# mLSTM half of the output projection between the attention heads, and layer norms worked tile by tile

**Profiler page.** One profiled execution on the slowest core, in us unless ns is written; L12 is line 12 of the kernel. 1 busy time (PEld: TensorE's weight loads), 2 busy tenths in 40 slices (PEclk: granted clock), 3 DMA queues, 4 the chain that ended last, 5 costly groups with the idle time before them and its releaser, 6 DMA issues.

```text
span 1582.7 us, 18718 instructions
## 1 busy us (share of the span) xinstructions
PE 1504.1 (95%) x7042; PEld 1236.9 (78%) x7042; DVE 1197.0 (76%) x1183; ACT 955.7 (60%) x792; POOL 18.6 (1%) x26
## 2 busy tenths in 40 slices
PE   7999899998999799999989999989999999999995
PEld 7767788877767688788868878868887887887883
DVE  4865644536865598888878889868888888888886
ACT  5354444336354477677757767757776776776773
POOL 1000000000000000000000000000000000000000
PEclk9987899998998699999999999999999999999998
DMA  9433555636333299999979989979999999998991
GB/s 349 155 107 107 177 173 191 196 97 211 107 107 107 91 359 375 343 326 372 345 261 370 378 298 365 387 274 315 378 344 323 375 357 318 370 379 298 367 382 46
DMA packets 171349, 430.50 MB, mean 272 GB/s; under 512 B 6721, under 2 KB 23105, under 8 KB 154993
## 3 DMA queue, kind: packets, MB, share of 16 engines
q1 hardware_dynamic: 170256, 423.22, 74.9%
q0 software_dynamic: 992, 5.93, 1.0%
HBM read 428.08 MB, written 1.05 MB: 271 GB/s over the span
## 4 chain that ended last, share of the span: by engine, by line
PE 92%; DVE 4%; ACT 2%; issue 1%; POOL 0%; DMA 0%; DVEq 0%; POOLq 0%
PE bank L530 25%; PE bank L532 25%; PE bank L531 25%; PE bank L517 3%; PE bank L753 2%; PE bank L827 2%; PE bank L857 2%; PE bank L564 1%; PE bank L565 1%; PE bank L566 1%; DVE x_tok L1159 1%; PE bank L506 0%; DVE work L1362 0%; DVE x_tok L1160 0%; DVE split L1168 0%
## 5 line engine op out<-in xcount | busy, mean ns | idle before, releaser
L1168 DVE TENSOR_TENSOR split<-ring,split 128x2048 fp32r<-128x2048 f32 (+1 forms) x397 | 899.1, 2272 | 247.4 <-ACT split L925 246.8
L925 ACT CAST split<-ring 128x2048 fp32r<-128x2048 f32 (+1 forms) x397 | 753.3, 1898 | 264.0 <-PE bank L532 264.0
L530 PE MATMUL bank<-split,xs 128*128 128x512 f32 (+3 forms) x1248 | 491.7, 394 | 15.8 <-issue 9.8
L532 PE MATMUL bank<-split,xs 128*128 128x512 f32 (+3 forms) x1248 | 481.5, 386 | 0.0
L531 PE MATMUL bank<-split,xs 128*128 128x512 f32 (+3 forms) x1248 | 481.4, 386 | 0.0
L530 PEld LDWEIGHTS bank<-split,xs 128*128 128x128 f32 x1248 | 238.4, 191 | 62.4 <-issue 15.4
L532 PEld LDWEIGHTS bank<-split,xs 128*128 128x128 f32 x1248 | 237.1, 190 | 45.5
L531 PEld LDWEIGHTS bank<-split,xs 128*128 128x128 f32 x1248 | 237.8, 191 | 43.0 <-issue 1.2
L530 PE MATMUL bank<-split,hs 128*128 128x512 f32 x536 | 210.6, 393 | 1.4 <-DVE hs L1422 1.4
L532 PE MATMUL bank<-split,hs 128*128 128x512 f32 x536 | 209.0, 390 | 0.0
L531 PE MATMUL bank<-split,hs 128*128 128x512 f32 x536 | 208.9, 390 | 0.0
(11 more groups left out here) (193 smaller groups left out, 940.0 us busy)
## 6 DMA issues: line engine op xcount, KB each, us to landing
ring<-moe_gate SPq DMA_DIRECT2D x112, 1024.0 KB, 7.1
ring<-moe_up SPq DMA_DIRECT2D x112, 1024.0 KB, 7.2
ring<-moe_down SPq DMA_DIRECT2D x112, 1024.0 KB, 6.8
ring<-w_in SPq DMA_DIRECT2D x16, 1024.0 KB, 8.3
ring<-ffn_gate SPq DMA_DIRECT2D x11, 1024.0 KB, 5.1
ring<-ffn_up SPq DMA_DIRECT2D x11, 1024.0 KB, 5.1
ring<-ffn_down SPq DMA_DIRECT2D x11, 1024.0 KB, 5.1
ring<-w_out SPq DMA_DIRECT2D x8, 1024.0 KB, 4.9
```

The source lines that it names most:

```text
L530: mm(o, ah, hi[:, kk, cols], start=first and kk == 0, stop=False)
L532: r = mm(o, al, hi[:, kk, cols], start=False, stop=last and kk == k - 1)
L925: copy(run.parts(i)[0], run.raw(i)[:, 0:k * n].rearrange("p (k n) -> p k n", k=k)).then_inc(hi_ok, 1)
L1168: tt(lo, run.raw(i)[:, 0:k * n].rearrange("p (k n) -> p k n", k=k), hi.bitcast(F32), ALU.subtract).then_inc(lo_ok, 1)
```

**Old kernel.**

| | before |
|---|---|
| Time, median of 3 runs | 1585.22 us (1584.37 to 1590.45) |
| Span of the profiled execution | 1582.7 us |
| TensorE busy | 1504.1 us (95%) |
| VectorE busy | 1197.0 us (76%) |
| ScalarE busy | 955.7 us (60%) |
| One weight split: ScalarE, VectorE | 1.9 us, 2.3 us (128x2048) |
| TensorE's share of the chain that ended last | 92% |

**Computes.**

```python
for l in range(DEPTH):
    proj = x @ w_in[l]
    ...
    ml_out = (jax.nn.sigmoid(mo.astype(jnp.float32)) * hm).astype(x.dtype)
    ...
    at_out = dsa_attention(aq_r, ak_r, av_h, iq_r, ik_r, iw)
    mix = jnp.concatenate([ml_out, at_out], -1) @ w_out[l]
    x = layer_norm(ALPHA * x + mix, ln1_g[l], ln1_b[l])
    if l % 2 == 0:
        ffn = swiglu(x, ffn_w_gate[j], ffn_w_up[j], ffn_w_down[j])
    else:
        ffn = moe_ffn(x, moe_w_router[j], moe_b_router[j], moe_w_gate[j], moe_w_up[j], moe_w_down[j])
    x = layer_norm(ALPHA * x + ffn, ln2_g[l], ln2_b[l])
```

**Change tried.** In `attention`, `ml_part(g, q)` computes group g of the mLSTM half in one bank. Groups 0 to 2 stand after heads 5 to 7, group 3 behind the loop; VectorE adds each to x_tok (`ml_part_add`). The mLSTM transposes and splits come earlier. The attention half then goes tile 0 first. `first_columns` does tile 0's transposes and first products of a layer, then tile 1's; the first gate of the dense part and its last down products go the same way. `layer_norm` finishes tile 0 before it begins with tile 1, with `between()` (the split of tile 0's transposes and a weight split) in the middle. ScalarE's order follows, and the copies of the whole transposed x come after those of the high parts of both tiles.

```diff
-        EARLY_SPLIT = (4, 6)
-        MIX_TR = ((0, 0, 6), (1, 0, 6), (0, 1, 6), (1, 1, 7))
+        EARLY_SPLIT = 4
+        MIX_TR = ((0, 0, 6), (1, 0, 6), (0, 1, 6), (1, 1, 3))
+        ML_PART_BANK = (6, 6, 6, 7)
...
+            def first_columns(l):
+                run = in_run(l)
+                for t in range(T):
+                    x_transposes(2 * l, t)
+                    for i in range(2):
+                        k, w = run.shapes[i]
+                        pe.wait_ge(lo_ok, run.count(i + 1))
+                        pe.wait_ge(xs_lo, XS_IN[l] + 2 * t + i + 1)
+                        r = product(bank[t][:, 0:w], run, i,
...
+                        if t == 1:
+                            r.then_inc(w_read, 1)
+                        elif i == 1:
+                            r.then_inc(proj_t0[l], 1)
...
+                def ml_part(g, q):
+                    t, c = divmod(g, 2)
+                    pe.wait_ge(lo_ok, run.count(q + 1))
+                    return product(bank[ML_PART_BANK[g]][:, :], run, q,
+                                   lambda kk: [xs[:, m, 2 * q + kk, t * P:(t + 1) * P] for m in range(2)], 2,
+                                   slice(c * CH, (c + 1) * CH), q == 0, q == 1)
...
+                    if h == 3:
+                        pe.wait_ge(mix_ml[l], 1)
+                        mix_transposes(0)
                     if h >= 4:
                         values(h - 4)
-                    if h == 5:
-                        mix_transposes(0)
-                    if h == 8:
+                    if h == 4:
                         pe.wait_ge(xs_lo, XS_MIX[l] + 1)
                         mix_transposes(1)
+                    if 5 <= h < 8:
+                        if h == 5:
+                            pe.wait_ge(xs_lo, XS_MIX[l] + 2)
+                        else:
+                            pe.wait_ge(ml_part_in[l], h - 5)
+                        ml_part(h - 5, 0)
+                        ml_part(h - 5, 1).then_inc(ml_part_mm[l], 1)
+
+                ml_part(3, 0).then_inc(w_read, 1)
+                ml_part(3, 1).then_inc(w_read, 1)
+                pe.wait_ge(ml_part_in[l], 3)
+                for t in range(T):
+                    pe.wait_ge(mix_at[l], t + 1)
+                    mix_transposes(2 + t)
+                for t in range(T):
+                    pe.wait_ge(xs_lo, XS_MIX[l] + 3 + t)
+                    for q in (2, 3):
...
             def router():
-                pe.wait_ge(xt_ready, 12)
                 pe.wait_ge(in_rows, 48)
                 for t in range(T):
+                    x_transposes(3, t)
+                for t in range(T):
+                    pe.wait_ge(xt_ready, 10 + 2 * t)
...
-            x_evacuate(0, lambda: split_hi(in_run(0), 0))
-            split_hi(in_run(0), 1)
+            x_hi(0, 0)
+            for i in range(2):
+                split_hi(in_run(0), i)
+            x_hi(0, 1)
+            for t in range(T):
+                x_whole(0, t)
...
             def layer_norm(l, which, src, sums=None, between=None):
...
                     nc.vector.bn_aggr(mv[:, t, :], stats[:, t]).then_inc(var_ok[l], 1)
-                dve.wait_ge(in_ln, 16 * (2 * l + which + 1))
-                for t in range(T):
+                    if t == 0:
+                        dve.wait_ge(in_ln, 16 * (2 * l + which + 1))
+                    elif between:
+                        between()
                     c = slice(t, t + 1)
...
+                def first_tile():
+                    if l == 0:
+                        x_lo(XS_DENSE, 0)
+                    split_lo(turn_run(0) if l else dense_run(), 1)
+
+                layer_norm(l, 0, x_tok, residual, first_tile)
```

More of the change, by code:

```diff
@@ L236, in build_program @@
         mtr_mm, op_mm = layer_sem("mtr_mm"), layer_sem("op_mm")
+        ml_part_mm, ml_part_in = layer_sem("ml_part_mm"), layer_sem("ml_part_in")
         half_read = layer_sem("half_read")
@@ L493, in _, with x_transposes @@
             tr = nc.tensor.transpose
-            def x_transposes(stage):
-                for t in range(T):
[L498 to L507, removed]
+            def x_transposes(stage, t):
+                if stage:
+                    pe.wait_ge(x_ready, (stage - 1) * T + t + 1)
+                else:
+                    pe.wait_ge(in_x[t], 16)
+                    pe.wait_ge(in_ident, 16)
+                for h in range(2):
+                    for j in range(4):
+                        k = 4 * h + j
+                        i = tr(bank[4 + 2 * t + h][:, j * P:(j + 1) * P], x_tok[:, t, k * P:(k + 1) * P], ident)
+                    i.then_inc(xt_mm, 1)
             def token_halves(l, n, banks, done, halves=(0, 1)):
@@ L533, in product @@
                 return r
+            def first_columns(l):
[7 more added lines that the diff above has]
+                        r = product(bank[t][:, 0:w], run, i,
+                                    lambda kk: [xs[:, m, 4 * i + kk, t * P:(t + 1) * P] for m in range(2)], k,
+                                    slice(0, w), i == 0, i == 1)
+                        if t == 1:
+                            r.then_inc(w_read, 1)
+                        elif i == 1:
+                            r.then_inc(proj_t0[l], 1)
             def split_columns(l, i, banks, first, last):
@@ L541, in split_columns @@
                 for t in range(T):
-                    if i < 2:
-                        pe.wait_ge(xs_lo, XS_IN[l] + 2 * t + i + 1)
                     r = product(banks[t][:, 0:w], run, i,
@@ L570, in attention @@
                 c0 = FIRST_IN[l]
-                for i in range(4):
-                    split_columns(l, i, bank[i // 2 * 2:i // 2 * 2 + 2], i % 2 == 0, i % 2 == 1)
+                first_columns(l)
+                for i in range(2, 4):
+                    split_columns(l, i, bank[2:4], i % 2 == 0, i % 2 == 1)
                 pe.wait_ge(proj_ev[l], T)
@@ L706, in mix_transposes @@
                     i.then_inc(mtr_mm[l], 1)
+                run = out_run(l)
+                def ml_part(g, q):
[4 more added lines that the diff above has]
+                                   slice(c * CH, (c + 1) * CH), q == 0, q == 1)
                 for h in range(AT_H + 4):
@@ L714, in attention @@
                         prob_transposes(h - 2)
+                    if h == 3:
+                        pe.wait_ge(mix_ml[l], 1)
+                        mix_transposes(0)
                     if h >= 4:
                         values(h - 4)
-                    if h == 5:
-                        mix_transposes(0)
-                    if h == 8:
+                    if h == 4:
                         pe.wait_ge(xs_lo, XS_MIX[l] + 1)
                         mix_transposes(1)
-                pe.wait_ge(xs_lo, XS_MIX[l] + 2)
@@ L724, in attention @@
[L724 to L740, removed]
@@ L741, in attention @@
-                x_transposes(2 * l + 1)
+                    if 5 <= h < 8:
+                        if h == 5:
+                            pe.wait_ge(xs_lo, XS_MIX[l] + 2)
+                        else:
+                            pe.wait_ge(ml_part_in[l], h - 5)
[4 more added lines that the diff above has]
+                pe.wait_ge(ml_part_in[l], 3)
@@ new lines, in attention @@
+                for t in range(T):
[4 more added lines that the diff above has]
+                    for q in (2, 3):
+                        pe.wait_ge(lo_ok, run.count(q + 1))
+                        for c in range(2):
+                            i = product(bank[2 * t + c][:, :], run, q,
+                                        lambda kk: [xs[:, m, 2 * q + kk, t * P:(t + 1) * P] for m in range(2)], 2,
+                                        slice(c * CH, (c + 1) * CH), q == 2, q == 3)
+                            if q == 3 and 2 * t + c < 3:
+                                i.then_inc(op_mm[l], 1)
+                        if t == 1:
+                            i.then_inc(w_read, 1)
@@ L754, in transposes, with token_tile @@
                     i.then_inc(ht_mm, 1)
+                def token_tile(part, u, n, i, n_chunks, t, w):
+                    k = run.shapes[i][0]
+                    if part == "down":
+                        for half in range(2):
+                            r = product(bank[4 + 2 * t + half][:, :], run, i,
+                                        lambda kk: [hidden_split(u, tiles)[:, t, m, 2 * n + kk, :] for m in range(2)],
+                                        k, slice(half * CH, (half + 1) * CH), u == 0 and n == 0,
+                                        u == n_units - 1 and n == n_chunks - 1)
+                    else:
+                        r = product(bank[(0 if part == "gate" else 2) + t][:, 0:w], run, i,
+                                    lambda kk: x_of(t, 4 * n + kk), k, slice(0, w), n == 0, n == n_chunks - 1)
+                    return r
@@ L756, in units @@
                 for part, u, chunks in stops:
                     w = width(u)
```

(142 more changed lines are left out.)

**Forecast.** Where the change acts, TensorE was taken as the bound, or idle in a short chain. Terms 2 - 3.5 + 1.5 + 3.7 + 3.3 = +7 us, rounded down to +5, gave 1590 us, range 1578 to 1600.

**After the run.** The kernel needs nearly the same time, 0.45% more.

The changed kernel takes 1594.38 us (median of 6 runs, 1593.29 to 1596.41) against 1587.18 us for the kernel before beside it (6 runs, 1584.37 to 1590.45). The ratio is 1.0045, with a 95% interval of 1.0031 to 1.0059: slower by about 7 us, or 0.45%. The six runs of the kernel before lie in two groups (1584.37 to 1585.22 and 1589.15 to 1590.45 us) with the median between them, and its profiled execution is of the shorter group, so the profiled spans (1582.7 and 1591.5 us) are 8.8 us apart where the medians are 7.2.

The account below looks back on a forecast made before the run.

Parts of the forecast that it names:

- The last layer norm: End of the program: tile 1's statistics (1.3 us) and ScalarE's chain (2.0 us) no longer run under tile 0's, +3.3 us.
- The start: Program start: tile 1's transposes, two copies and a subtract between products, third weight split behind four more copies, +3.7 us.
- The heads and the output projection: Attention of each layer: mLSTM products moved between heads, where TensorE has no idle time, about +1 us a layer.
- the head work: Heads behind the wide products: they would run at full clock rate, 4.7 us saved.
- TensorE's short waits: New waits: about 3.5 us in the head loop, and 2.5 us in the tail for tile 0's and the fourth weight split.
- the clock came back: Between the heads: wide products bring the full clock back about 2.4 us after they start.
- the projection's products: Output projection: 36 products with slow start add 9.4 us to the loop; the tail loses 8.2 and 1.2 us.
- The norms inside: First norm of layer 0 and norm after the dense part: tile 0 starts earlier, each gains 1 to 2 us, -3.5 in the sum.
- The router: Router: needs tile 1, which is held up, so it comes about 1.5 us later.

**Why the prediction had the total right and most of its parts not.**

The prediction was 1590 us with a range of 1578 to 1600: a sum of +7 us, rounded down to +5, over the 1585.22 us then known of the kernel before. The change measured +7.2 us (1594.38 against 1587.18, ratio 1.0045), and 8.8 us between the two profiled executions. That the total lies near is luck. By the traces the parts that were in the sum come to +2.4 us where it had +7, and the largest single part, +6.5 us, was not in it.

- **Main cause, missed: the place of the expert loop in TensorE's program, +6.5 us.** The sum had no term for the experts, as the change edits nothing there. But the change put 14 more semaphore instructions into TensorE's program ahead of the hardware loop over the experts, which runs three times and so jumps back to its beginning twice. Behind each jump the traces show pieces of the program, 16,384 bytes each, on their way, and TensorE goes on 1.2 to 1.9 us after one has landed. It stands still for 4.3 to 4.7 us until the first piece is there, and where it has used that up before the second has come, it waits again. With the loop 14 instructions further on, the first piece ends ahead of the 6th product behind the jump (a product is a weight load and a matmul) where it ended ahead of the 13th, and a jump costs 10.6 us where it cost 7.4. With 14 semaphore instructions that wait for nothing added to the kernel before and nothing else, the second stop came ahead of the 6th product too and the experts took 7.0 us more; the whole kernel took 1596.14 us against 1585.49, of which some 5 us in the profiled execution had arisen ahead of the added instructions. With 24 added to the changed kernel the second stop was gone, and it fell from 1594.38 to 1587.38 us.
- **The last layer norm, forecast +3.3 us, right.** Tile 1's statistics and ScalarE's chain of two functions with a table load between them no longer run under tile 0's work. The trace shows +3.4 us, and with the old order of that norm alone put back the changed kernel took 1591.01 us, 3.4 us less.
- **The start, forecast +3.7 us, too high: +2.1 us.** Tile 1's transposes and split do stand between the first products (1.03 and 1.06 us). The third weight split, said to wait behind four more copies, made TensorE wait for only 0.41 us.
- **The heads and the output projection (the projection's mLSTM half now stands between the heads), forecast about +1 us a layer: -1.2 and -1.3 us.** The mechanism held: TensorE was already full between the heads, and what came of moving products there is the clock. Behind the first wide group the granted clock is 1.00 until the end of the heads, and the scores of one head take 0.92 us in place of 1.65. The sizes were off: the head work saved 6.5 us in layer 0 (two heads fell from 3.6 and 3.4 us to 1.8 us each, what follows the last scores from 6.3 to 3.2 us; 4.7 us forecast), and TensorE's short waits grew from 1.1 to 4.3 us, by 3.2 us (6.0 forecast). Against that, the clock came back 4.4 us after the first wide product where the forecast had 2.4, so the projection's products took about 1.8 us more where the forecast had them even.
- **The norms inside, forecast -3.5 us together: -1.5 us.** In the first norm of layer 0 the first gate product comes 5.3 us after the last one of the projection, where it came 10.2 us after it (2.7 us of gain were forecast there, 4.9 came). Most of it is given back before tile 1 is through: 12 products run at half clock in place of 5, about 1.4 us, and tile 1's transposes and the wait for their split stand between products, 2.2 us.
- **The router, forecast +1.5 us: +0.9 us.** It needs both tiles, and tile 1 comes later.

The step that failed is therefore the one left out: it was taken for granted that a stage whose code is untouched keeps its time, and the experts took 6.5 us more. The last norm, forecast correctly, is half the size of it. What the change was about is at most a small gain: with the loop moved on by 24 more instructions, past the end of that piece, and the old order of the last norm, the changed kernel took 1584.00 us, 0.9980 of the kernel before (0.9968 to 0.9992).

**What to carry to other kernels.**

In a kernel with a hardware loop, a change ahead of the loop shifts the loop in each engine's program: compare the stretches around the jumps back before you credit a difference to the work, and look for idle time put down to "issue" there. A few semaphore instructions, placed where the engine waits anyway, move the loop and cost nothing that can be seen; if they change the length of the stretches with a jump by several us, as 14 of them did here, placement is the cause. Doing one tile to the end before the next pays only where other work waits for tile 0; at the end of a program nothing does, and the wait that the second tile used to hide comes into the open.

**What the runs showed of the hardware that was not expected.**

- Each jump back of TensorE's loop over the experts cost 7.3 to 11.0 us: 4.3 to 5.3 us without a product, in all six profiled kernels, and then products at a granted clock of 0.50 (0.43 us apart in place of 0.23) for 2.7 to 5.3 us, or for 9.2 to 10.1 us where a second stop of 2.4 to 2.9 us lies between them. Where the first piece of the program was used up before the second had come, TensorE went on 4.9 to 5.6 us after its first product, 1.2 to 1.5 us after the second piece had landed.
- Products at half clock can hide a stop: at the second jump of the kernel before twelve of them took 5.3 us and no stop is seen (the second piece landed at 1064.66 us, and the 13th product started at 1066.05 us), while at the first jump the clock came back with the seventh and TensorE stood still for 1.17 us.
- The same kernel's runs differ by up to 7 us (1583.48 to 1590.45 us in 29 runs of the kernel before, in two groups with nothing between 1585.49 and 1587.91 us). Two traces suggest how: the kernel before and the one with 14 semaphore instructions more are the same program up to the router, and there the second is 5.1 us behind. It fell back mostly in a few short stretches in which its products started about twice as far apart as those of the first: by 1.0 us at 16 us, 1.0 us at 136 us, 0.5 us at 169 us, 1.5 us at 335 us, 1.1 us at 371 us. The rows below are of the third. That the two groups of runs come from this is not shown, and what decides when the clock comes back is left open.

```profile
168.00:170.00 2.00, 2.00 (x8) 1.52 (x8) 2.00 (x2) 1.45 (x1) 0.00 (x0) 0.72 0.76 315
170.00:172.00 2.00, 2.00 (x10) 1.67 (x9) 2.00 (x2) 0.00 (x0) 0.00 (x0) 1.00 0.24 25
```

```profile
169.00:171.00 2.00, 2.00 (x6) 1.60 (x5) 2.00 (x2) 1.71 (x1) 0.00 (x0) 0.50 0.85 352
171.00:173.00 2.00, 2.00 (x9) 1.61 (x8) 2.00 (x2) 0.00 (x0) 0.00 (x0) 0.90 0.09 7
```

The first fence is the kernel before, the second the one with 14 semaphore instructions more, whose products began 1.3 us later; the last three columns are the granted clock, the DMA share and GB/s.
